# The triangular inverse of the delta rule in 32x32 products, with bf16 products of constants before its waits

## What was changed

The inverse up to level 4 needs only the two 32x32 blocks on the diagonal of each 64x64 matrix. These are now kept as four strips of 32 partitions (two chunks, two halves) by 32 columns for each head, so X, its transpose and Y are half as wide, and a product is 24 matmuls of 32x32 instead of 12 of 64x64. At level 5 only the crossing block is computed, 12 matmuls of 32x32 from one half's partitions to the other's, with no masked copy from GpSimd. At level 1 the transpose is accumulated in PSUM (identity times X_1, then Y times X_1), which makes 48 matmuls of it. The last level writes the upper and lower half of the result in two VectorE instructions with row masks. Ahead of the waits of both functions three 128x128x128 bf16 products of constants go to an unused part of the bank; nothing reads them.

```diff
--- before.py
+++ after.py
@@ -1460,6 +1460,8 @@
     GATE = {0: slice(0, H), 1: slice(H, 2 * H)}
     QG, KBE, BETA, KD = range(4)
     CHUNKS = 2 * (STEPS - 1)
+    HC, TOP = C // 2, LEVELS - 1
+    HW, CROSS = H * HC, slice(H * HC, 2 * H * HC)
     with ExitStack() as ctx:
         ctx.callback(nc.all_engine_barrier)
         sb = lambda name, shape: ctx.enter_context(nc.sbuf_tensor(name, shape, F32))
@@ -1481,8 +1483,11 @@
         seq_sum_r = sb_r("d_seq_sum", [P, P])
         wgt = sb("d_weights", [P, H, 2, C])
         mats = sb("d_matrices", [P, LATE, H, 2, C])
-        L = sb("d_minus_L", [P, 2, LEVELS, H, C])
-        X_1, X, X_T, Y = (sb(f"d_{n}", [P, 2, H, C]) for n in ("inverse_first", "inverse", "inverse_turning", "LX"))
+        L = sb("d_minus_L", [P, 2, TOP, H, C])
+
+        X_1 = sb("d_inverse_first", [P, 2, H, C])
+        X, X_T, Y = (sb(f"d_{n}", [P, 2, H, HC]) for n in ("inverse", "inverse_turning", "LX"))
+        lower_rows, upper_rows = sb("d_lower_rows", [P, 1]), sb("d_upper_rows", [P, 1])
         XT = sb("d_inverse_T", [P, H, C])
         v_beta, k_beta, k_decay = (K["ring"][:, n * LATE * W:(n + 1) * LATE * W].rearrange("p (l w) -> p l w", l=LATE)
                                    for n in range(3))
@@ -1541,6 +1546,9 @@
         parts = lambda t: t.rearrange("p (j a c) -> p j a c", a=2, c=C)
         rows = lambda t: t.rearrange("p h c -> p (h c)")
 
+        strips = [(slice(g * HC, (g + 1) * HC), slice(g % 2 * HC, (g % 2 + 1) * HC)) for g in range(P // HC)]
+        firsts, seconds = ([strips[2 * c + a][0] for c in range(2)] for a in range(2))
+
 
 
 
@@ -1552,7 +1560,7 @@
         X_order = [(k + a, l) for k in ROUNDS for a, l in ((1, 0),) + turns if has(k + a, l) and l < last_level(k + a)]
         Y_count, X_count = ({e: i + 1 for i, e in enumerate(order)} for order in (Y_order, X_order))
         XT_count = Y_count
-        L_order = [(n, l) for n in range(STEPS) for l in range(1, last_level(n) + 1)]
+        L_order = [(n, l) for n in range(STEPS) for l in range(1, min(last_level(n) + 1, TOP))]
         L_count = {e: i + 1 for i, e in enumerate(L_order)}
 
         def columns(n):
@@ -1694,7 +1702,7 @@
 
             def later_masks(n, levels):
                 for l in levels:
-                    if has(n, l):
+                    if has(n, l) and l < TOP:
                         mask_L(n, l).then_inc(s["L_ready"], 1)
 
             def squared(n):
@@ -1736,12 +1744,23 @@
 
         @block.tensor
         def _(pe):
-            def quadrants(bank, lhs, rhs):
+            def diagonal(bank, lhs, rhs):
+                for i in range(H):
+                    for r, own in strips:
+                        last = pe.matmul(bank[r, i * HC:(i + 1) * HC], lhs(r, own, i), rhs(r, own, i), start=True, stop=True)
+                return last
+
+            def crossing(bank, to, lhs, rhs):
                 for i in range(H):
                     for c in range(2):
-                        r = rows_of[c]
-                        last = pe.matmul(bank[r, i * C:(i + 1) * C], lhs(r, i), rhs(r, i), start=True, stop=True)
+                        last = pe.matmul(bank[to[c], CROSS.start + i * HC:CROSS.start + (i + 1) * HC], lhs(c, i), rhs(c, i),
+                                         start=True, stop=True)
                 return last
+
+            def occupy(bank):
+
+                for _ in range(3):
+                    pe.matmul(bank[:, W:W + P], ident_half[:], mask_half[:, 0, 0, :], start=True, stop=True)
 
             def norms(n):
                 pe.wait_ge(s["squares_ready"], n + 1)
@@ -1811,25 +1830,46 @@
             def first_inverse(n):
                 pe.wait_ge(s["X_1_ready"], n + 1)
                 bank_free("X_ready0", X_count, (n, 0))
-                quadrants(ps_X[:, 0], lambda r, i: X_1[r, n % 2, i, :], lambda r, i: K["ident"][r, r]).then_inc(s["Z_done0"], 1)
+                diagonal(ps_X[:, 0], lambda r, own, i: X_1[r, n % 2, i, own], lambda r, own, i: K["ident"][r, r]
+                         ).then_inc(s["Z_done0"], 1)
 
             def lower_times_inverse(n, l):
-                pe.wait_ge(s["L_ready"], L_count[n, l])
+                bank_free("Y_ready", Y_count, (n, l))
+                occupy(ps_Y)
+                if l < TOP:
+                    pe.wait_ge(s["L_ready"], L_count[n, l])
                 pe.wait_ge(s["X_ready0"], X_count[n, l - 1])
-                bank_free("Y_ready", Y_count, (n, l))
-                quadrants(ps_Y, lambda r, i: L[r, n % 2, l, i, :], lambda r, i: X[r, n % 2, i, :]).then_inc(s["Y_done"], 1)
+                if l < TOP:
+                    last = diagonal(ps_Y, lambda r, own, i: L[r, n % 2, l, i, own], lambda r, own, i: X[r, n % 2, i, :])
+                else:
+                    last = crossing(ps_Y, seconds, lambda c, i: mats[firsts[c], late(n), i, 1, HC:],
+                                    lambda c, i: X[firsts[c], n % 2, i, :])
+                last.then_inc(s["Y_done"], 1)
 
             def add_to_inverse(n, l):
                 b = n % 2
                 turned = X_1 if l == 1 else X_T
+                bank_free("X_ready1", XT_count, (n, l))
+                occupy(ps_X[:, 1])
                 pe.wait_ge(s["Y_ready"], Y_count[n, l])
                 if l > 1:
                     pe.wait_ge(s["X_ready1"], XT_count[n, l - 1])
                 if l < last_level(n):
                     bank_free("X_ready0", X_count, (n, l))
-                    quadrants(ps_X[:, 0], lambda r, i: turned[r, b, i, :], lambda r, i: Y[r, b, i, :]).then_inc(s["Z_done0"], 1)
-                bank_free("X_ready1", XT_count, (n, l))
-                quadrants(ps_X[:, 1], lambda r, i: Y[r, b, i, :], lambda r, i: turned[r, b, i, :]).then_inc(s["Z_done1"], 1)
+                    diagonal(ps_X[:, 0], lambda r, own, i: turned[r, b, i, own if l == 1 else slice(0, HC)], lambda r, own, i: Y[r, b, i, :]
+                             ).then_inc(s["Z_done0"], 1)
+                if l == 1:
+                    for i in range(H):
+                        for r, own in strips:
+                            out, before = ps_X[r, 1, i * HC:(i + 1) * HC], X_1[r, b, i, own]
+                            pe.matmul(out, K["ident"][r, r], before, start=True, stop=False)
+                            last = pe.matmul(out, Y[r, b, i, :], before, start=False, stop=True)
+                elif l < TOP:
+                    last = diagonal(ps_X[:, 1], lambda r, own, i: Y[r, b, i, :], lambda r, own, i: turned[r, b, i, :])
+                else:
+                    last = crossing(ps_X[:, 1], firsts, lambda c, i: Y[seconds[c], b, i, :],
+                                    lambda c, i: turned[seconds[c], b, i, :])
+                last.then_inc(s["Z_done1"], 1)
 
             def solved(n):
                 pe.wait_ge(s["X_ready1"], XT_count[n, last_level(n)])
@@ -2042,7 +2082,8 @@
 
             def product_copied(n, l):
                 act.wait_ge(s["Y_done"], Y_count[n, l])
-                act.activation(rows(Y[:, n % 2]), ps_Y[:, 0:W], ACT.Identity).then_inc(s["Y_ready"], 1)
+                at_bank = slice(0, HW) if l < TOP else CROSS
+                act.activation(rows(Y[:, n % 2]), ps_Y[:, at_bank], ACT.Identity).then_inc(s["Y_ready"], 1)
 
             def wT_copied(n):
                 act.wait_ge(s["wT_done"], n + 1)
@@ -2128,6 +2169,13 @@
 
         @block.vector
         def _(dve):
+            dve.memset(ps_X[:, 1, CROSS], 0.0)
+            dve.memset(ps_Y[:, CROSS], 0.0)
+            for t, rows_in in ((upper_rows, firsts), (lower_rows, seconds)):
+                dve.memset(t[:], 0.0)
+                dve.drain()
+                for r in rows_in:
+                    dve.memset(t[r], 1.0)
             dve.memset(sums[:], 0.0)
             dve.tensor_copy(seq_sum_r[:], seq_sum[:, 0])
             dve.tensor_copy(ident_half[:], K["ident"][:])
@@ -2202,17 +2250,31 @@
 
             def inverse_begun(n):
                 dve.wait_ge(s["Z_done0"], X_count[n, 0])
-                dve.tensor_copy(rows(X[:, n % 2]), ps_X[:, 0, 0:W]).then_inc(s["X_ready0"], 1)
+                dve.tensor_copy(rows(X[:, n % 2]), ps_X[:, 0, 0:HW]).then_inc(s["X_ready0"], 1)
 
             def inverse_updated(n, l):
 
-                x, x_T, first = rows(X[:, n % 2]), rows(X_T[:, n % 2]), rows(X_1[:, n % 2])
+                x, x_T = rows(X[:, n % 2]), rows(X_T[:, n % 2])
                 if l < last_level(n):
                     dve.wait_ge(s["Z_done0"], X_count[n, l])
-                    dve.tensor_tensor(x, x, ps_X[:, 0, 0:W], ALU.add).then_inc(s["X_ready0"], 1)
+                    dve.tensor_tensor(x, x, ps_X[:, 0, 0:HW], ALU.add).then_inc(s["X_ready0"], 1)
                 dve.wait_ge(s["Z_done1"], XT_count[n, l])
-                dve.tensor_tensor(x_T if l < last_level(n) else rows(XT[:]), first if l == 1 else x_T, ps_X[:, 1, 0:W], ALU.add
-                                  ).then_inc(s["X_ready1"], 1)
+                if l == 1:
```

(15 more changed lines are left out.)

## The program it belongs to

```python
kb = k * beta
lower = jnp.where(strict, jnp.einsum("...id,...jd->...ij", kb, k) * decay, 0.0)
rhs = jnp.concatenate([v * beta, kb * jnp.exp(gc)[..., None]], -1)
sol = lax.linalg.triangular_solve(lower + jnp.eye(chunk, dtype=F32), rhs,
                                  left_side=True, lower=True, unit_diagonal=True)
```

## The kernel as it stood

| what | us |
|---|---|
| time before, median of 3 | 1292.31 |
| the profiled execution, its time | 1291.88 |
| its span, slowest core (6) | 1290.1 |
| spans of the eight cores | 1276.2 to 1290.1 |
| TensorE busy, multiplies | 1143.6 (89%) |
| TensorE busy, weight loads | 1036.8 (80%) |
| VectorE, ScalarE, GpSimd busy | 660.1, 491.2, 267.3 |
| first and last product of the inverse start at | 524.2, 888.6 |

### One profiled run, no edit

One profiled execution on the slowest core, in us unless ns is written; L12 is line 12 of the kernel. 1 busy time (PEld: TensorE's weight loads), 2 busy tenths in 40 slices (PEclk: granted clock), 3 DMA queues, 4 the chain that ended last, 5 costly groups with the idle time before them and its releaser, 6 DMA issues. The chain is left out here.

```text
span 1290.1 us, 32125 instructions; the slowest of 8 cores (1276.2 to 1290.1 us)
## 1 busy us (share of the span) xinstructions
PE 1143.6 (89%) x13532; PEld 1036.8 (80%) x13532; DVE 660.1 (51%) x1342; ACT 491.2 (38%) x1121; POOL 267.3 (21%) x489
## 2 busy tenths in 40 slices
PE   6969999998999944799898999998687959999994
PEld 6958988987999933699898889987354949999993
DVE  2047356274372543446454555544665567777443
ACT  0055336157132332224343434332345335555331
POOL 1001010020001053545444445530310010000000
PEclk9999989898899976789999999999789969999998
DMA  6645656854446312300222010000740505555531
GB/s 201 204 147 186 204 160 198 234 124 127 116 123 180 107 25 42 73 3 16 64 48 60 16 35 21 4 3 5 201 144 1 163 17 165 174 169 170 162 112 37
DMA packets 68815, 136.84 MB, mean 106 GB/s; under 512 B 11552, under 2 KB 36960, under 8 KB 68672
## 3 DMA queue, kind: packets, MB, share of 16 engines
q1 hardware_dynamic: 65344, 123.83, 33.1%
q10 hardware_dynamic: 2336, 8.46, 2.2%
q0 software_dynamic: 992, 2.50, 0.6%
HBM read 120.92 MB, written 13.95 MB: 105 GB/s over the span
## 5 line engine op out<-in xcount | busy, mean ns | idle before, releaser
L398 PE MATMUL ps_feature<-hT_high,w_in_high 128*128 128x512 f32 (+2 forms) x440 | 154.7, 352 | 5.7 <-DVE hT_low L579 5.3
L399 PE MATMUL ps_feature<-hT_low,w_in_high 128*128 128x512 f32 (+2 forms) x440 | 152.0, 346 | 0.0
L400 PE MATMUL ps_feature<-hT_high,w_in_low 128*128 128x512 f32 (+2 forms) x440 | 151.0, 343 | 0.0
L2400 PE MATMUL ps_own<-own_in_high,own_w_high 128*128 128x290 f32 (+1 forms) x416 | 126.7, 304 | 18.9 <-DVE own_w_low L2520 9.7
L1681 POOL TENSOR_TENSOR d_minus_L<-d_matrices,delta_level_T 128x384 f32<-128x384 f32 x100 | 97.9, 1000 | 155.2 <-DVE d_matrices L2200 155.2
L358 PEld LDWEIGHTS ps_feature<-cond_silu,w_ada_ring 128*128 128x128 f32 x768 | 120.0, 246 | 12.4 <-DMA w_ada_ring<-in_w_ada 10.2
L2520 DVE TENSOR_TENSOR own_w_low<-const_ring,own_w_high 128x1024 fp32r<-128x1024 f32 x74 | 90.5, 1225 | 76.0 <-ACT own_w_high L2467 75.9
L358 PE MATMUL ps_feature<-cond_silu,w_ada_ring 128*128 128x2 f32 x768 | 117.9, 287 | 10.0 <-DMA w_ada_ring<-in_w_ada 10.0
L2401 PE MATMUL ps_own<-own_in_low,own_w_high 128*128 128x290 f32 (+1 forms) x416 | 123.9, 298 | 0.0
L2402 PE MATMUL ps_own<-own_in_high,own_w_low 128*128 128x290 f32 (+1 forms) x416 | 123.3, 296 | 0.0
L2467 ACT ACTIVATE own_w_high<-const_ring 128x1024 fp32r<-128x1024 f32 x74 | 78.2, 1059 | 93.5 <-PE ps_own L2402 56.2
(11 more groups left out here) (379 smaller groups left out, 2459.2 us busy)
## 6 DMA issues: line engine op xcount, KB each, us to landing
w_ada_ring<-in_w_ada SPq DMA_DIRECT2D x48, 512.0 KB, 4.7
const_ring<-in_w_in SPq DMA_DIRECT2D x45, 512.0 KB, 6.2
const_ring<-in_w_gate SPq DMA_DIRECT2D x22, 512.0 KB, 3.4
const_ring<-in_w_up SPq DMA_DIRECT2D x22, 512.0 KB, 3.3
const_ring<-in_w_down SPq DMA_DIRECT2D x22, 512.0 KB, 3.4
x_tile<-in_x_prompt ACTq DMA_DIRECT2D x16, 512.0 KB, 6.4
d_convT<-scratch_convT SPq DMA_DIRECT2D x16, 384.0 KB, 3.6
scratch_convT<-conv_sum SPq DMA_DIRECT2D x18, 256.0 KB, 2.5
```

The lines of the kernel that those rows point to most:

```text
L398: pe.matmul(out, high[:, cols], h_high, start=(k == 0), stop=False)
L399: pe.matmul(out, high[:, cols], h_low, start=False, stop=False)
L400: last = pe.matmul(out, low[:, cols], h_high, start=False, stop=(k == DC - 1))
L2400: pe.matmul(out, high[:, cols], rhs_high(k), start=(k == 0), stop=False)
```

## Timing with the edit

Run time went up by 10.1%.

The changed kernel takes 1419.32 us (median of 4 runs, 1413.14 to 1431.96) against 1290.51 us (4 runs, 1287.40 to 1293.33): a ratio of 1.101, with a 95% interval of 1.093 to 1.109. It is 129 us slower. In some runs, whatever the kernel, the cores of one half of the chip show a lower granted clock and take longer; the ratios here leave such runs out.

A forecast was written before the change was run, and what follows sets the result against it. The prediction took TensorE to set the pace in the delta stage. Per round 3.9 us gained, less 1.3 and 1.8, left 0.8, or 13 us; with 5 us back for fetch gaps, 1292 - 13 + 5 = 1284 us, range 1258 to 1318.

The forecast's parts named there:

- net gain of 13 us: Delta stage: 3.9 us gained a round, less 1.3 for bf16 products and 1.8 for shape changes, 0.8 us a round.
- 66 us from smaller products: Inverse products in the delta stage: 5.8 instead of 10.5 us a round, 0.8 worth nothing, 3.9 us gained.
- The cost of a small pair, put at 8 ns: Inverse products: a 32x32 load and multiply pair takes a quarter of 29 ns, 7 ns, taken as 8.
- The cost of the bf16 products of constants and of the changes of tile shape: Delta stage, each round: eight groups of three bf16 products on the path, 1.3 us; about twelve more shape changes, 1.8 us.
- nearly twice the instructions cost some more fetch gaps of about 2.4 us each, 5 us back: TensorE's instruction fetch: more instructions bring some more gaps of about 2.4 us each, adding 5 us to the time.
- TensorE at full clock in the stage before: Delta stage before the change: TensorE sets the pace, 37.2 of 40 us busy at full clock.
- a small pair can't be issued faster than 17 ns: Rival, inverse products: inverse costs what it did, constants and shape changes come on top, about 1325 us; slower had 0.33.
- the one third given to "slower": Whole kernel: chance 0.33 of being slower by over 0.5%, against 0.45 faster and 0.22 within 0.5%.

## Afterwards

### Why the prediction was wrong

The prediction was 1284 us with a range of 1258 to 1318 us; the kernel takes 1419 us. It summed a net gain of 13 us (66 us from smaller products, less 53 us for bf16 products of constants and changes of tile shape) and gave 5 us back for pauses in instruction fetch.

The main cause of the 129 us: the change doubles the pairs of the inverse (a pair is a weight load and a multiply), each so short that TensorE uses up a 16 KB block of instructions (128 pairs) in 1.1 us, where a block takes at least 2.1 us from the start of its transfer to its first use. So TensorE stands still, 1.3 us on average and up to 2.9 us, and in 45 of 47 pauses went on 1.2 to 1.7 us after a block had landed. Such pauses grew from 6.3 to 59.8 us in the stage, and TensorE's granted clock there fell from 0.96 to 0.75 on average, dropping to 1.2 GHz behind them. With half as many pairs of the same 32x32 shape on the same strips, each over twice the columns (the results of three heads were another computation's), the kernel took 1288.8 us, ratio 0.9987 to before: pauses 7.7 us, clock 0.89.

Point by point:

- The cost of a small pair, put at 8 ns, was right: 8.5 ns at full clock, 48 pairs in 0.41 us (a product before: 24 pairs in 0.70 us). Over 720 pairs a round and 17 rounds that is some 75 us less issue time (10.5 - 6.1 = 4.4 us a round, an estimate from these numbers). The Trainium skill, page TensorEngine Tiling (Array Packing), section Instruction Overhead, gives about 60 cycles of overhead for each matmul, so that one of a single column takes as long as one of 60; at 2.4 GHz that is 25 ns (an estimate from the page's figure). The trace agrees as far as it goes: with four strips side by side, each strip takes a pair in 4 x 8.5 = 34 ns, not less than 25.
- The cost of the bf16 products of constants and of the changes of tile shape was put at 3.1 us a round, 53 us in all. Put alone into the kernel before they cost 38 us; left out of the changed kernel they give 16 us back, and left out of the one with half the pairs some 28 us. So this term was too large, not too small. The Trainium skill, page TensorEngine Tiling (Array Packing), section Key Properties, says that a change of tiling mode drains TensorE. The trace agrees in that such a change costs time: 0.62 us pass from the start of a 48-pair product to that of the next group where the shape changes behind it (713.39 to 714.01), against 0.41 us where it doesn't. Whether a drain takes the 0.21 us, the trace doesn't show.
- The step that failed: "nearly twice the instructions cost some more fetch gaps of about 2.4 us each, 5 us back". The term was mis-sized by ten: it measured 53.5 us (59.8 - 6.3). It was put at about two more gaps, from the number of instructions, and left out how fast they are used: before, 128 pairs of 29 ns lasted 3.7 us, now 128 of 8.5 ns last 1.1 us.
- The step that was missing: the clock. The prediction saw TensorE at full clock in the stage before and had no term for its fall. A mean of 0.75 over 498 us is about 249 us at half clock, against 30 us before (0.96 over 370); if all work in them takes double, the 219 us more at half clock cost up to 110 us (an upper estimate: a 32x32 pair took 13 ns at half clock against 8.5, not double). In the kernel before, with its 64x64 products, pauses of 1.8 us put behind 33 products, 59.5 us in sum, brought the clock from 0.96 to 0.82 and cost 95 to 103 us.
- The Trainium skill, page TensorE: Matmul & The Clock Gate, section Part 1: The HAM clock gate, says: "the default state is throttled, and activity releases the throttle." The trace agrees: with twelve constants in each place the clock was 0.88, with three 0.75, with none 0.69, the pauses at 60 to 65 us in all three kernels.
- Together: 53.5 us of pauses, up to 110 us of clock and 16 to 38 us of constants, less 75 us of shorter issue, come to at most 105 to 127 us, against 129 us measured. These are estimates that overlap (some pauses fall in stretches at half clock), so this is no exact account, and how the loss divides between pauses and clock in the changed kernel is not shown.
- The way in which the prediction itself might have come out slower, that a small pair can't be issued faster than 17 ns, was the wrong one: the pairs were issued at 8.5 ns, and that was the trouble. Its 1325 us don't follow from its terms either. With the inverse at its old cost and 53 us on top it is 1292 + 53 = 1345 us, and 720 pairs of 17 ns take 12.2 us a round and not 10.5, some 29 us more. So the one third given to "slower" rested on a mechanism that did not occur.

What stays open: with few pauses the 32x32 kernels still ran at 0.85 (no constants) and 0.89 (with them), not at 0.96 to 0.98; whether for want of work in the array or for the waits for GpSimd was not separated. That the pauses are waits for instructions rests on their place inside products, on their spacing near multiples of 128 pairs, on their end 1.2 to 1.7 us after a block of that size had landed, and on their going away with half the pairs. What no run shows is why the next block isn't fetched earlier: at 4.3 us apart on average the blocks leave time for it. Halving the pairs also made each longer (12.5 ns at full clock) and the runs of small pairs without a break shorter, and these two were not separated.

### What to carry to other kernels

Before splitting products into smaller ones that run side by side, work out how long TensorE needs for 128 pairs (one 16 KB block of instructions). At 3.7 us (the old products) and at 1.6 us (half the pairs) the stage had 6 to 8 us of pauses, at 1.1 us it had 60. Where the time comes near 1 us, the instruction stream can set the pace and not the array, and fewer matmuls with more columns on the same strips are worth more (1288.8 against 1419.3 us here, and 1270.0 without constants; both with wrong results for three heads, so these are prices and not finished kernels). Price every new pause twice, for its length and for the half clock behind it: 60 us of pauses of 1.8 us cost 95 to 103 us. Full-array products of constants do lift the clock (0.69, 0.75, 0.88 with none, three, twelve), but here they never paid for themselves (1403, 1419, 1478 us).

### What the runs showed that was not expected

- Pauses of 1.8 us, some 10 to 20 us apart, are enough to bring the clock down again and again: 0.96 to 0.82 over the stage with unchanged products.
- Four strips of 32x32 take pairs at 8.5 ns from one engine, and at half clock in 13 ns, not double.
- The instruction queue brought TensorE's instructions in blocks of 16.4 KB, 256 instructions. All but one of the stretches between pauses held within ten of a multiple of 128 pairs, and 45 of 47 pauses ended 1.2 to 1.7 us after a block had landed.
